# Three middle levels of a blocked triangular inverse, done as 32x32 products on the diagonal instead of 64x64 products

## The chip, the cores and the metric

The kernel runs on one core of a Trainium2 chip. The metric is the device time of one execution in microseconds; lower is better. Engines are named as the profile names them: PE (TensorE, matmuls), PEld (its weight loads), DVE (VectorE), ACT (ScalarE), POOL (GpSimd), SP (SyncE).

## The reference

A two-layer decoder trunk over 512 tokens of width 1024 in float32. The change lies in layer 0, in the RWKV-7 time mix of its mixer: 8 heads of dimension 64, each with a recurrent 64x64 state.

```
def step(state, inp):
    r_t, w_t, k_t, v_t, kk_t, a_t = inp
    s_kk = jnp.einsum('bhij,bhj->bhi', state, kk_t)
    state = (state * w_t[:, :, None, :]
             - s_kk[..., None] * (kk_t * a_t)[:, :, None, :]
             + v_t[..., None] * k_t[:, :, None, :])
    return state, jnp.einsum('bhij,bhj->bhi', state, r_t)
...
_, y = lax.scan(step, state0, xs)
```

The rest of the trunk (four SwiGLU blocks, sliding-window and forgetting attention, gated embeddings, norms) is the same in both kernels.

## The kernel before

The scan is computed in 8 chunks of C = 64 tokens (NC = 8). Within a chunk the steps depend on each other through a unit triangular 64x64 matrix, one for each head and chunk, whose inverse is needed. It is built by doubling: after level L the inverse of every diagonal block of 2^(L+1) tokens is complete. Level 0 is elementwise; levels 1 to 5 (LEVELS = 6) each take three products per matrix: X = A_level' M, then M X and its transposed twin, which are subtracted from M and from its transpose. `a_lev` holds the part of A that level L adds, cut out by a mask; its blocks have 2^(L+1) tokens, so 8, 16 and 32 at levels 2, 3 and 4, and 64 at level 5.

The 8 heads go through as two halves h = 0 and 1 of four heads, and each half as two pairs q = 0 and 1. For one q there are 16 matrices (8 chunks, 2 heads): even chunks lie on partitions 0 to 63, odd chunks on 64 to 127, so a "product" of one q is a call of `tokens_to_tokens` (L1866) with 16 matmuls of 64x64 by 64x64 in float32, alternating between the upper left and the lower right quarter of the PE array. The profile records a float32 matmul as two LDWEIGHTS and two MATMULs. In this document "product" always means such a group of 16 matrices.

`xs(h, level)` (L1927) issues the two X products (q = 0, 1) into `rb(q, 2)`. ACT copies each to `m_x` (`x_copied`, L2101, L2106). `ms(h, level)` (L1937) issues for each q the product M X into `rb(q, 3)` and its twin into `rb(q, 0)`; DVE subtracts them from `m_x` and `mt_inv` (`level_done`, L2239, with L2243 and L2248). POOL makes `a_lev` of the next level once X of this one is done (`a_level`, L2434, L2440). So a level is six products on PE.

All engines run code whose order is written out by hand, without loops in this part. On PE, work of another kind stands between the levels. For h = 0 it is the front of the second half: between levels 2 and 3 `ss` (L1639, 16 small matmul records), between 3 and 4 `rk_summed` (L1648, 4 records of 512 columns), and behind level 4 `kq_turned` (L1604, 8 records), then level 5. For h = 1 it is the tail of the first half: `yz(0, 1)` (L1862, 32 records) in level 2, `g(0)` (L2015, 4 records of 512 columns) in level 3, and `y_turned(0)` behind level 4. After level 5 come `w_and_e`, `gq`, `hs` and `yc` (L1875, L1888), then the sequential product `z` over the chunks.

The weights of the big layers don't move in this part; the data queues are quiet from 541 to 660 us.

Of the kernel before, what the change touches and what calls it, by code (L numbers as in the profile page):

```python
# [36 lines left out]
C = 64  # L37
NC = T // C
LEVELS = 6
# [66 lines left out]
def trunk(nc, dram, out, stages=STAGES):  # L106

    ctx = ExitStack()
    with ctx:
        def sb(name, shape, dt=F32, stack=ctx):  # L110
            return stack.enter_context(nc.sbuf_tensor(name, shape, dt))
# [57 lines left out]
        x = sb("x", [P, DT, T])  # L169
# [121 lines left out]
        def placed(kib, name, shape):  # L291

            at(kib)
            return view(name, shape)
# [16 lines left out]
        m_x = placed(XN + 16, "m_x", [P, 2, 2, NC, C])  # L311
        mt_inv = placed(XN + 24, "mt_inv", HEADS_BY_TOKEN)
        a_lev = placed(XN + 28, "a_lev", HEADS_BY_TOKEN)
# [99 lines left out]
        R, steps_of = {}, {}  # L413
# [798 lines left out]
        def even_tensor(pe, st):  # L1212
# [89 lines left out]
            for tile, part, which in sorted(between, key=lambda item: item[0]):  # L1302
                groups(done, min(tile, EVEN_JOBS * DT))
                done = max(done, min(tile, EVEN_JOBS * DT))
                part(*which)
            groups(done, EVEN_JOBS * DT)
            rwkv_tensor(pe, st)

        def even_scalar(act, st):
# [237 lines left out]
        def seen(e, name, h, q):  # L1547

            steps = steps_of[name]
            e.wait_ge(R[name], 2 * (h * len(steps) + steps.index(name)) + q + 1)  # L1550

        def level_seen(e, name, h, level, q):

            e.wait_ge(R[name], 2 * (h * (LEVELS - 1) + level - 1) + q + 1)
# [18 lines left out]
        def rb(q, k):  # L1573
            return bank[4 * q + k]
# [21 lines left out]
        def of_chunk(c):  # L1596
            return slice(c % 2 * C, (c % 2 + 1) * C)

        def of_head(hh):
            return slice(hh * HD, (hh + 1) * HD)  # L1600
# [246 lines left out]
        def rwkv_tensor(pe, st):  # L1847
# [18 lines left out]
            def tokens_to_tokens(dst, operands, parts=1, part=0, chunks=range(NC)):  # L1866


                for i in range(chunks[0] // 2, (chunks[-1] + 1) // 2):
                    for pair in (((2 * i, 0), (2 * i + 1, 1)), ((2 * i, 1), (2 * i + 1, 0))):  # L1870
                        for k, (lhsT, rhs) in enumerate(operands):
                            for c, hh in pair:
                                j = 2 * i + hh
                                at = ((j - chunks[0]) * parts + part) * C
                                mm = nc.tensor.matmul(dst[of_chunk(c), at:at + C], lhsT(j, of_chunk(c)),  # L1875
                                                      rhs(j, of_chunk(c)), start=k == 0,
                                                      stop=k == len(operands) - 1)
                return mm

            def tokens_to_dims(dst, operands, parts=1, part=0):  # L1880


                for i in range(NC // 2):
                    for pair in (((2 * i, 0), (2 * i + 1, 1)), ((2 * i, 1), (2 * i + 1, 0))):
                        for k, (lhsT, rhs) in enumerate(operands):
                            for c, hh in pair:
                                j, at = 2 * i + hh, (i * parts + part) * C
                                mm = nc.tensor.matmul(dst[c % 2][of_head(hh), at:at + C], lhsT(j, of_chunk(c)),  # L1888
                                                      rhs(j, of_chunk(c)), start=k == 0,
                                                      stop=k == len(operands) - 1)  # L1890
                return mm
# [35 lines left out]
            def xs(h, level):  # L1927
                for q in range(2):
                    level_seen(pe, "a_level", h, level, q)
                    if level == 1:  # L1930
                        seen(pe, "m0", h, q)
                    else:
                        level_seen(pe, "m", h, level - 1, q)
                    tokens_to_tokens(rb(q, 2), [(lambda j, t: a_lev[t, q, j], lambda j, t: m_x[t, q, 0, j])]
                                     ).then_inc(R["x"], 1)

            def ms(h, level):  # L1937
                for q in range(2):
                    level_seen(pe, "x_copied", h, level, q)
                    if level == 1:  # L1940
                        seen(pe, "mt0", h, q)
                    else:
                        level_seen(pe, "mt", h, level - 1, q)
                    if level + 1 < LEVELS:
                        tokens_to_tokens(rb(q, 3), [(lambda j, t: mt_inv[t, q, j], lambda j, t: m_x[t, q, 1, j])]
                                         ).then_inc(R["mx"], 1)
                    else:
                        pe.sem_inc(R["mx"], 1)
                    tokens_to_tokens(rb(q, 0), [(lambda j, t: m_x[t, q, 1, j], lambda j, t: mt_inv[t, q, j])]
                                     ).then_inc(R["mxt"], 1)  # L1950

            def w_and_e(h):
                for q in range(2):
# [12 lines left out]
            def gq(h):  # L1966
                for q in range(2):
                    seen(pe, "we_copied", h, q)
                    for part, src in enumerate((btok[h], am2[h])):
                        mm = tokens_to_dims((rb(q, 3), rb(q, 0)), [(lambda j, t: m_x[t, q, 0, j],  # L1970
                                                                    lambda j, t: src[t, q, j])], 2, part)
                    mm.then_inc(R["gq"], 1)

            def hs(h):
                for q in range(2):
                    tokens_to_dims((rb(q, 1), rb(q, 2)),
                                   [(lambda j, t: ktok[h][t, q, j], lambda j, t: vtok[h][t, q, j]),
                                    (lambda j, t: btok[h][t, q, j], lambda j, t: m_x[t, q, 1, j])]
                                   ).then_inc(R["h"], 1)
# [50 lines left out]
            f(0)  # L2030
            front[0]()
            xs(0, 1)
            front[1]()
            ms(0, 1)
            front[2]()
            xs(0, 2)
            ms(0, 2)
            front[3]()
            xs(0, 3)
            ms(0, 3)  # L2040
            front[4]()
            xs(0, 4)
# [1058 lines left out]
```

## Time and profile before

| | |
|---|---|
| median of three runs | 2158.17 us (2155.11, 2158.17, 2158.19) |
| profiled execution | 2155.7 us, its span 2153.9 us |
| PE matmul busy | 2096.7 us, 97% of the span, 15226 records |
| DVE, ACT, POOL busy | 1425.3, 857.1, 740.6 us |
| levels 1 to 5, both halves | about 542 to 583 and 611 to 645 us |

A row of the profile with "xN" counts N instructions. Busy time of PE is modelled from matmuls that overlap, so a busy PE can also be one that waits between short matmuls. In the granted clock 1.00 is 2.4 GHz and 0.50 is 1.2 GHz. "issue" is time in which an engine waited for nothing that the profile shows. The DMA queues q8 and q14 of the kind "instruction" carry the engines' programs, not data.

### The profile page before, as it was taken

The page shows a single profiled execution, that of the slowest core. Times are in us where ns is not written, and L with a number is a line of the kernel's source. Part 1 is how long each engine was busy: PE and PEld are TensorE (multiplying, and loading weights), DVE is VectorE, ACT ScalarE, POOL GpSimd, SP SyncE. Part 2 cuts the span into 40 slices and gives each one's busy share as a digit, 9 for nine tenths or more (in the row PEclk, how much of TensorE's full clock was granted, in tenths as well). Part 3 has the DMA queues.
Part 4 walks back from the last instruction along what each step waited for, and adds up shares of the span by engine and source line. Part 5 has one row for each costly group of instructions (what it writes and reads, how often), then busy time and mean ns, then how long its engine had stood idle before and what let it go on. Part 6 is the DMA issues. An engine that isn't in the chain of part 4 may idle for free.

```text
span 2153.9 us, 37864 instructions
## 1 busy us (share of the span) xinstructions
PE 2096.7 (97%) x15226; PEld 1817.6 (84%) x15226; DVE 1425.3 (66%) x1747; ACT 857.1 (40%) x1157; POOL 740.6 (34%) x648
## 2 busy tenths in 40 slices
PE   7999999998989999999999999999999999999998
PEld 6989898777887898989778899997677689898977
DVE  6847576667855785757768665667666677565774
ACT  5424243443323343334444343434444344343444
POOL 3323244435541223323332141433333322332332
PEclk9999999999999999999999999999999999999999
DMA  5333333221002433333342333324223233333332
GB/s 157 89 108 102 95 89 90 87 59 40 4 4 63 115 98 99 102 104 95 92 127 79 99 98 98 108 71 126 78 78 97 59 104 93 108 92 105 94 99 81
DMA packets 366507, 192.95 MB, mean 90 GB/s; under 512 B 11039, under 2 KB 363409, under 8 KB 366369
## 3 DMA queue, kind: packets, MB, share of 16 engines
q1 hardware_dynamic: 364128, 185.11, 30.8%
q0 software_dynamic: 2224, 5.86, 0.9%
q8 instruction: 103, 1.69, 0.3%
q14 instruction: 36, 0.29, 0.0%
q10 hardware_dynamic: 16, 0.00, 0.0%
HBM read 188.81 MB, written 2.13 MB: 89 GB/s over the span
## 4 chain that ended last, share of the span: by engine, by line
PE 88%; DVE 6%; ACT 2%; issue 2%; POOL 1%; DMA 0%; ACTq 0%; SPq 0%; DVEq 0%; POOLq 0%
PE bank L466 13%; PE bank L468 13%; PE bank L467 13%; PE bank L628 11%; PE bank L629 11%; PE bank L630 11%; PE bank L1875 2%; PE bank L2522 2%; DVE w_lo L456 2%; PE bank L2524 2%; PE bank L2523 2%; PE bank L1230 1%; PE bank L1232 1%; PE bank L1231 1%; PE bank L2539 1%
## 5 line engine op out<-in xcount | busy, mean ns | idle before, releaser
L456 DVE TENSOR_TENSOR w_lo<-w_raw,w_hi 128x2048 fp32r<-128x2048 f32 (+3 forms) x191 | 391.4, 2049 | 149.2 <-ACT w_hi L451 148.2
L451 ACT CAST w_hi<-w_raw 128x2048 fp32r<-128x2048 f32 (+3 forms) x193 | 283.5, 1469 | 397.4 <-PE bank L630 160.1
L614 POOL TENSOR_TENSOR sums<-w_raw 128x512 f32<-128x512 f32 x68 | 94.7, 1393 | 768.5 <-DMA w_raw<-in_ffn_w_gu_dram 511.5
L466 PE MATMUL bank<-h_hi,w_hi 128*128 128x512 f32 x704 | 275.5, 391 | 1.7 <-DVE w_lo L456 1.5
L467 PE MATMUL bank<-h_hi,w_lo 128*128 128x512 f32 x704 | 274.2, 389 | 0.0
L468 PE MATMUL bank<-h_lo,w_hi 128*128 128x512 f32 x704 | 274.1, 389 | 0.0
L970 DVE SCALAR_TENSOR_TENSOR x<-bank,x 128x512 f32<-128x512 f32 (+1 forms) x96 | 66.3, 690 | 166.7 <-PE bank L468 165.6
L466 PEld LDWEIGHTS bank<-h_hi,w_hi 128*128 128x128 f32 x704 | 132.2, 188 | 34.6 <-issue 4.8
L628 PE MATMUL bank<-t_hi,s_hi 128*128 128x256 f32 x544 | 154.5, 284 | 1.8 <-issue 1.8
L468 PEld LDWEIGHTS bank<-h_lo,w_hi 128*128 128x128 f32 x704 | 132.2, 188 | 27.7
L628 PE MATMUL bank<-xn_hi,w_hi 128*128 128x256 f32 x544 | 154.4, 284 | 0.0
L467 PEld LDWEIGHTS bank<-h_hi,w_lo 128*128 128x128 f32 x704 | 132.2, 188 | 26.2
L628 PE MATMUL bank<-t_hi,w_hi 128*128 128x256 f32 x544 | 154.0, 283 | 0.0
L629 PE MATMUL bank<-t_hi,w_lo 128*128 128x256 f32 x544 | 154.0, 283 | 0.0
L630 PE MATMUL bank<-t_lo,w_hi 128*128 128x256 f32 x544 | 153.9, 283 | 0.0
L629 PE MATMUL bank<-xn_hi,w_lo 128*128 128x256 f32 x544 | 153.9, 283 | 0.0
L630 PE MATMUL bank<-t_lo,s_hi 128*128 128x256 f32 x544 | 153.9, 283 | 0.0
L629 PE MATMUL bank<-t_hi,s_lo 128*128 128x256 f32 x544 | 153.9, 283 | 0.0
L630 PE MATMUL bank<-xn_lo,w_hi 128*128 128x256 f32 x544 | 153.9, 283 | 0.0
L466 PE MATMUL bank<-xn_hi,w_hi 128*128 128x512 f32 x328 | 131.3, 400 | 10.6 <-DVE w_lo L3028 5.7
L467 PE MATMUL bank<-xn_hi,w_lo 128*128 128x512 f32 x328 | 128.7, 392 | 0.0
L468 PE MATMUL bank<-xn_lo,w_hi 128*128 128x512 f32 x328 | 128.6, 392 | 0.0
(386 smaller groups left out, 5448.8 us busy)
## 6 DMA issues: line engine op xcount, KB each, us to landing
w_raw<-in_ffn_w_gu_dram SPq DMA_DIRECT2D x176, 512.0 KB, 5.1
w_raw<-in_ffn_w_down_dram SPq DMA_DIRECT2D x128, 256.0 KB, 3.1
w_raw<-in_ffn_w_down_dram SPq DMA_DIRECT2D x64, 192.0 KB, 3.2
w_raw<-in_even_w_in_dram SPq DMA_DIRECT2D x40, 256.0 KB, 3.3
w_raw<-in_ple_w_gate_dram SPq DMA_DIRECT2D x16, 512.0 KB, 3.8
w_raw<-in_fox_w_in_dram SPq DMA_DIRECT2D x16, 512.0 KB, 5.1
w_raw<-in_even_w_out_dram SPq DMA_DIRECT2D x16, 256.0 KB, 3.5
w_raw<-in_fox_w_in_dram SPq DMA_DIRECT2D x16, 256.0 KB, 4.4
```

Of the source, the lines that this page charges most:

```text
L451: nc.scalar.copy(w_hi[slot][:, 0:tiles], w_raw[slot][:, 0:tiles]).then_inc(w_hi_ready, 1)
L456: nc.vector.tensor_tensor(w_lo[slot][:, 0:tiles], w_raw[slot][:, 0:tiles], w_hi[slot][:, 0:tiles].bitcast(F32), ALU.subtract).then_inc(w_r ...
L466: nc.tensor.matmul(dst, w[0], hi[:, k], start=k == 0, stop=False)
L467: nc.tensor.matmul(dst, w[1], hi[:, k], start=False, stop=False)
L468: last = nc.tensor.matmul(dst, w[0], lo[:, k], start=False, stop=k == tiles - 1)
L614: nc.gpsimd.tensor_tensor(sums[:, 0:4], w[:, 8:12], w[:, 12:16], ALU.add).then_inc(sums_made, 1)
L628: nc.tensor.matmul(dst, w[0][:, k], b[0][:, k], start=k == 0, stop=False)
L629: nc.tensor.matmul(dst, w[1][:, k], b[0][:, k], start=False, stop=False)
L630: last = nc.tensor.matmul(dst, w[0][:, k], b[1][:, k], start=False, stop=k == 3)
L970: return nc.vector.scalar_tensor_tensor(x[:, ds(j)], bank[2 * slot][:], 0.5, x[:, ds(j)], ALU.mult, ALU.add)
L1875: mm = nc.tensor.matmul(dst[of_chunk(c), at:at + C], lhsT(j, of_chunk(c)), rhs(j, of_chunk(c)), start=k == 0, stop=k == len(operands) - 1)
L2522: nc.tensor.matmul(dst, hi, xn_hi[:, k], start=k == 0, stop=False)
```

## The change

At levels 2, 3 and 4 the matrices multiplied are zero outside their two 32x32 diagonal blocks. There each 64x64 matmul is replaced by two 32x32 matmuls, one for each block. The four blocks of two matmuls lie on partitions 0, 32, 64 and 96 and so on four diagonal pieces of the PE array. The 32x32 blocks off the diagonal are no longer written; they hold the zeros that level 1, still a full product, left in the three PSUM banks. Levels 1 and 5 are as before, and so are all instructions of the other engines.

```diff
+            def quarters(dst, lhsT, rhs):
+                H = C // 2
+                for i in range(NC // 2):
+                    for pair in (((2 * i, 0), (2 * i + 1, 1)), ((2 * i, 1), (2 * i + 1, 0))):
+                        for c, hh in pair:
+                            for b in range(2):
+                                j, r = 2 * i + hh, slice(c % 2 * C + b * H, c % 2 * C + (b + 1) * H)
+                                cols = slice(b * H, (b + 1) * H)
+                                mm = nc.tensor.matmul(dst[r, j * C + b * H:j * C + (b + 1) * H],
+                                                      lhsT(j, r)[:, cols], rhs(j, r)[:, cols],
+                                                      start=True, stop=True)
+                return mm
+
+            def level_product(level, dst, lhsT, rhs):
+                if 1 < level < LEVELS - 1:
+                    return quarters(dst, lhsT, rhs)
+                return tokens_to_tokens(dst, [(lhsT, rhs)])
...
-                    tokens_to_tokens(rb(q, 2), [(lambda j, t: a_lev[t, q, j], lambda j, t: m_x[t, q, 0, j])]
-                                     ).then_inc(R["x"], 1)
+                    level_product(level, rb(q, 2), lambda j, t: a_lev[t, q, j], lambda j, t: m_x[t, q, 0, j]
+                                  ).then_inc(R["x"], 1)
...
-                        tokens_to_tokens(rb(q, 3), [(lambda j, t: mt_inv[t, q, j], lambda j, t: m_x[t, q, 1, j])]
-                                         ).then_inc(R["mx"], 1)
+                        level_product(level, rb(q, 3), lambda j, t: mt_inv[t, q, j], lambda j, t: m_x[t, q, 1, j]
+                                      ).then_inc(R["mx"], 1)
...
-                    tokens_to_tokens(rb(q, 0), [(lambda j, t: m_x[t, q, 1, j], lambda j, t: mt_inv[t, q, j])]
-                                     ).then_inc(R["mxt"], 1)
+                    level_product(level, rb(q, 0), lambda j, t: m_x[t, q, 1, j], lambda j, t: mt_inv[t, q, j]
+                                  ).then_inc(R["mxt"], 1)
```

## Rows read from the trace of the kernel before

**Rows 1.** The page, parts 1 and 4: busy time, chain by engine.
```profile
PE 2096.7 (97%) x15226; PEld 1817.6 (84%) x15226; DVE 1425.3 (66%) x1747; ACT 857.1 (40%) x1157; POOL 740.6 (34%) x648
...
PE 88%; DVE 6%; ACT 2%; issue 2%; POOL 1%; DMA 0%; ACTq 0%; SPq 0%; DVEq 0%; POOLq 0%
```

**Rows 2.** Busy time by stretch: levels 2 to 4 of each half.
```profile
core 0: us, PE busy (x) PEld busy (x) DVE busy (x) ACT busy (x) POOL busy (x), PEclk, DMA share, GB/s
551.70:575.96 24.26, 22.81 (x597) 21.18 (x597) 24.26 (x35) 4.58 (x10) 14.12 (x10) 0.93 0.01 3
618.98:639.57 20.59, 19.86 (x619) 18.27 (x615) 12.61 (x22) 7.62 (x13) 7.51 (x6) 1.00 0.02 4
```

**Rows 3.** PE in order of time: three of the four products of ms(1, 2).
```profile
621.31 1.10 PE L1875 MATMUL bank<-m_x,mt_inv 64*64 64x64 f32 x32
622.25 1.10 PE L1875 MATMUL bank<-mt_inv,m_x 64*64 64x64 f32 x32
623.18 1.10 PE L1875 MATMUL bank<-m_x,mt_inv 64*64 64x64 f32 x32
```

**Rows 4.** PE in order of time: gq of h = 0, four 64x64 pieces.
```profile
588.70 0.69 PE L1888 MATMUL bank<-btok,m_x 64*64 64x64 f32 x32 [0.37 <-ACT m_x L2114]
589.22 0.65 PE L1888 MATMUL bank<-am,m_x 64*64 64x64 f32 x32
```

**Rows 5.** Who PE waited for, 541 to 660 us: total, times, longest.
```profile
PE bank L1875 <- issue: 2.5, 2, 1.3
...
PE bank L1888 <- issue: 0.6, 2, 0.4
```

**Rows 6.** Busy time by stretch, columns as in rows 2: stretches between issue waits.
```profile
587.36:590.57 3.21, 2.40 (x145) 2.13 (x137) 1.93 (x4) 1.21 (x4) 0.00 (x0) 1.00 0.03 8
590.57:594.02 3.45, 2.31 (x128) 2.17 (x128) 0.99 (x6) 1.30 (x4) 2.66 (x3) 1.00 0.02 5
...
652.42:655.87 3.45, 2.14 (x128) 2.00 (x128) 1.47 (x6) 1.29 (x4) 0.00 (x0) 1.00 0.02 5
...
621.95:625.63 3.68, 3.68 (x133) 3.68 (x130) 3.58 (x8) 0.85 (x2) 0.72 (x1) 1.00 0.02 4
```

**Rows 7.** DMA, 590.57 to 594.02 us: GB/s in 40 slices; packets, MB, share.
```profile
GB/s 0 0 0 0 0 0 0 0 0 0 0 0 190 0 0 0 0 0 0 0 0 0 0 0 0 0 0 0 0 0 0 0 0 0 0 0 0 0 0 0
...
q8 instruction: 1, 0.02, 1.7%
```

**Rows 8.** DMA, 652.42 to 655.87 us; its GB/s row is that of rows 7.
```profile
q8 instruction: 1, 0.02, 1.6%
```

**Rows 9.** DMA, 541 to 660 us.
```profile
q8 instruction: 25, 0.41, 1.5%
```

**Rows 10.** Busy time by stretch, columns as in rows 2: 541 to 660 us.
```profile
541.00:660.00 119.00, 107.78 (x3264) 99.03 (x3262) 78.84 (x132) 38.24 (x78) 48.48 (x37) 0.97 0.02 4
```

**Rows 11.** DMA, 587.36 to 590.57 us.
```profile
q8 instruction: 1, 0.02, 2.6%
```

**Rows 12.** Groups by form, 618.98 to 639.57 us: other engines' work per level.
```profile
L2440 POOL TENSOR_TENSOR a_lev<-am,masks 128x512 f32<-128x512 f32 x6 | 7.5, 1273 | 13.0 <-PE bank L1875 13.0
...
L2243 DVE TENSOR_TENSOR m_x<-m_x,bank 128x512 f32<-128x512 f32 x6 | 4.1, 681 | 1.9 <-PE bank L1875 1.9
L2106 ACT COPY m_x<-bank 128x512 f32<-128x512 f32 x6 | 3.5, 585 | 13.0 <-PE bank L1875 13.0
```

**Rows 13.** The chain in order of time, h = 1 around g(0): start, us, what.
```profile
627.08 1.93 PE bank L2015 x4
...
631.66 1.16 DVE tail_n L2300 x2
...
633.56 1.15 PE bank L1875 x32
```

**Rows 14.** PE in order of time: X products of h = 0, levels 3 and 4.
```profile
561.05 3.58 PE L1875 MATMUL bank<-m_x,a_lev 64*64 64x64 f32 x64 [1.40 <-POOL a_lev L2440]
...
570.21 2.08 PE L1875 MATMUL bank<-m_x,a_lev 64*64 64x64 f32 x64
```

**Rows 15.** Busy time by stretch, columns as in rows 2: around 561 us.
```profile
560.00:565.00 5.00, 3.95 (x84) 3.95 (x85) 5.00 (x11) 0.91 (x2) 3.78 (x4) 0.66 0.01 3
```

## The prediction, made before the changed kernel ran

> **What bounds the kernel now.** I read the page first. PE has work for 97% of the span, and the chain that ended last is 88% PE [rows 1], so time won or lost on PE shows. But the busy share says nothing on what limits PE where its matmuls are short. So I cut out the two stretches in which the changed products run, levels 2 to 4 with the work between them: 24.26 us for h = 0 and 20.59 us for h = 1, 44.85 us together [rows 2]. PE is busy in 94% and 96% of them. DVE is busy all of the first (24.26 of 24.26 us), but in the second only 12.61 us. So a faster PE would find DVE in its way in the first half, and a slower PE lengthens both.
>
> In order of time, a product of 32 records takes 0.93 us and they follow without a gap [rows 3]. That is 16 rounds of two records, one on each quarter of the array, 58 ns a round. The reader is to see in [rows 4] that two more quarters can be kept busy in the same time: 32 records there start within 0.52 us, four in 65 ns.
>
> Then the odd thing. In the waits of PE there are four that no engine ends, the longest 1.3 us, all in L1875 and L1888, 3.1 us in sum [rows 5]. They stand just where PE runs on four quarters. I marked off the stretch from one to the next. The stretch between two such waits holds exactly 128 matmuls and 128 weight loads, 256 instructions, and takes 3.45 us, once in each half [rows 6]. In each there is exactly one packet on the queue that carries the programs, of 0.02 MB [rows 7, 8]. Over 119 us there are 25 such packets of 0.41 MB in all [rows 9] for 3264 + 3262 instructions of PE [rows 10]: 261 to a packet, 63 bytes each. So PE's program comes in blocks of 256 instructions, a block at a time, and in these stretches PE ran dry. The nearest row without a wait is as telling: 621.95 to 625.63 holds 263 instructions, give or take records lost, and took 3.68 us [rows 6]. The levels as they are run at about the pace at which blocks arrive.
>
> **What a block costs.** In the dry stretch the packet starts in slice 13 of 40, 1.08 us after the block was opened, takes 1.7% of 16 engines' 3.45 us, which is 0.94 us, and PE goes on 1.43 us after it landed [rows 7]. So one block is requested when the one before it is opened, and none further ahead. 0.94 us is a quick packet: the 25 took 1.5% of 16 x 119 us, 1.14 us on average [rows 9], and one took 2.6% of 16 x 3.21, 1.34 us [rows 11]. I take 1.08 + 1.14 + 1.43 = 3.65 us for 256 instructions. The bounds: 3.45, the two dry stretches themselves, and 1.08 + 1.34 + 1.43 = 3.85.
>
> The Trainium skill, page "Runtime: NRT & Kernel Launch", section "Instruction fetch mechanics", states the same blocks of 256 instructions, and that the next is fetched while the current one runs; but it calls the cost of crossing a block "mostly hidden". By that rule nothing below would be added, and the change would go as the first rival. The waits of rows 5 go against it here.
>
> **The change part by part.** Removed: nothing that another engine does, no wait, no transfer. Per product 16 matmuls of 64 columns become 32 of 32 columns. In records that is 32 MATMULs and 32 LDWEIGHTS before (the count of [rows 3], and as many loads), 64 and 64 after: 128 instructions in place of 64. There are 2 halves x 3 levels x 6 = 36 such products, so 36 x 64 = 2304 instructions more, nine blocks.
>
> (a) The work of a product in the array. The trace has no 32x32 matmul. There are 64 records on four pieces, 16 rounds as before. If a round shrinks with its columns it is 29 ns, 0.47 us a product; if it does not, it is the 58 to 65 ns of [rows 3, 4], 0.93 to 1.04 us. Which of the two does not matter for the sum, because two products are one block, and a block takes 3.65 us to arrive: the array is hidden up to 1.83 us a product. Only if the four pieces did not overlap would it show (a rival).
>
> (b) The supply. The stretch of h = 0 has 18 products of 128, 32 instructions of `ss` and 8 of `rk_summed`: 2344 instructions. Counted back in steps of 256 instructions from the dry boundary at 590.57, a block ends 16 instructions into this stretch, at 551.93. From there boundaries fall every 3.65 us: nine blocks to instruction 2320, 551.93 + 9 x 3.65 = 584.8, and 24 instructions more end level 4 at 585.0, in place of 575.96: +9.0 us. `ss` and `rk_summed` (1.9 us each) fit into the blocks they stand in, since beside `rk_summed` there is some 1 us of other work in its block.
>
> The stretch of h = 1 has 18 x 128 + 64 + 8 = 2376 instructions. The 4.5 blocks added by h = 0 shift the boundaries by half a block: the first falls on instruction 112, and the boundary before it lies 144 instructions ahead of the stretch, some 2.1 us (64 instructions in 0.93 us), at 616.9 on the old clock. So the first is passed at 616.9 + 3.65 = 620.55. Eight more blocks end at 649.75, at instruction 2160. The last 216 instructions run at the array's pace, 1.25 us between the 0.85 and 1.6 of (a): 651.0 in place of 639.57, +11.4 us. `y_turned(0)` passes, then level 5 meets a boundary at 653.4 after 24 instructions, where it would have been at 652.3: +1.1 us. Together +12.5 us.
>
> (c) What lies beside. In a level of 768 instructions (11 us) POOL needs 2 x 1.27, DVE 4 x 0.68 and ACT 2 x 0.585 us [rows 12]: all three are covered where the level took 5.6 before, and covered better now. The one longer path is g(0), ACT, DVE, then x(1, 4): from the end of g at 629.0 to 633.56, 4.55 us [rows 13]. g(0) now ends near 635, so x(1, 4) could begin at 639.6; the supply lets it begin no earlier than about 640. Cover is thin there, 0.5 us, and if g were later it would cost what it is late. In h = 0, DVE's 24.26 us of work now has 33 us.
>
> (d) Behind the levels. The dry waits in gq to yc, 3.1 us in both halves, come from four pieces at work, and remain: with the boundaries half a block later in h = 0 I count some 2 us there in place of 1.6, and the second half is back on the old boundaries, nine whole blocks on. The recurrence over the chunks and all later stages only start later. I cost this at nothing; its bound is +-1 us.
>
> (e) The PE clock. PE now stands dry for half of each block. After the idle 1.40 us before x(0, 3) the granted clock was 0.66 over 5 us [rows 14, 15], and that pair of products took 3.58 us instead of 2.08, 1.5 us more. Slow array work inside the changed products is hidden by (a) (0.93 a product at 29 ns doubled, at most 2 x 1.04). Not hidden is that of the neighbours: at half clock `rk_summed` and g(0) would each overflow their block by about 1.5 us, and the 16 transposes and the X of level 5, 4 us in each half, would add up to 2.5 us each. So between 0 and +8 us; I take nothing in the likeliest case, and leave it to the range.
>
> The sum: 9.0 + 12.5 = **+21.5 us**. Against the profiled execution's own 2155.7 us that is 2177.2. The median of the runs is 2.5 us above that execution, and two of three runs lie there, so I say **2178 us**. A measurement of this kernel tells some 0.2%, 4 us, from no change.
>
> **The rivals.**
>
> Faster: the supply does not bind, or blocks come far earlier than I read. Then a product is 0.47 us, and a level is set by POOL (2.55 us), DVE (2.7) or the path X, copy, product, subtraction, 3 x 0.47 + 0.585 + 0.68 plus waits: about 3.2 us in place of 5.6. In h = 1 that is 3 x 2.4 = 7.2 us, in h = 0 DVE, without a free moment [rows 2], gives back 0 to 2. About -8 us, 2148. It takes over when a block takes less than a third of 5.6 us, 1.87; the shortest of the dry stretches took 3.21 [rows 6]. For it speaks only that it is the plain reading of the change. Chance 0.07. (The "mostly hidden" of the Trainium skill's "Runtime: NRT & Kernel Launch", cited above, would give this case.)
>
> No change: blocks arrive every 2.5 us when PE empties them in bursts (18.4 blocks x 2.5 = 46 us against 44.85). Against it: the dry stretches were such bursts already, and in both the request went out in the same slice [rows 7, 8]. 2158; chance 0.04.
>
> Much slower: pieces of 32 rows do not overlap, or each record keeps 58 ns. 64 x 29 = 1.9 us a product would just equal the supply; 64 x 58 = 3.7 us gives 36 x 3.7 = 134 us in place of 33, +100. The four quarters of [rows 4] overlap, so I see little for it. Anything in it over 1.83 us a product adds 36 times the excess. Chance 0.05.
>
> The forecast, supply in blocks: 0.84.
>
> **How the numbers follow.** Within the forecast the block's price of 3.45 to 3.85 moves 17 to 18 blocks by 0.2 each: 2174 to 2182. If requests in a burst go out half a us earlier, 3.2 us a block, it is 2170; the clock of (e) takes it to 2190. I leave a little under the low end: 2166 to 2190 holds the forecast's whole case but a few hundredths. All that is left out is the three rivals. Slower by over 0.2%: the forecast and the much slower rival, 0.89. Within 0.2%: 0.04. Faster: 0.07.
>
> **What would show it.** In the changed profile: 15226 + 1152 = 16378 matmul records, and nine instruction packets more. In levels 2 to 4, stretches of 128 matmuls and 128 loads of 3.45 to 3.85 us, each with a wait of PE on nothing ("issue") of 1.8 to 2.7 us at its boundary, 30 to 45 us of such waits in sum where there were 3.1; the share of PE in the chain falls and that of issue rises. The two stretches take 33 and 32 us. The array's own pace can be read inside a burst: 29 or 58 ns for four records. I would be wrong if the bursts had no such waits, if blocks followed at another pace than the dry ones, or if the waits ended at an engine. A clock of 0.5 in more than one window would show (e).

## The result, and the profile after

The changed kernel takes 2182.97 us (median of four runs, 2179.58 to 2186.07) against 2158.18 us before (median of four, 2155.11 to 2158.76): a ratio of 1.0122, 95% interval 1.0107 to 1.0138. It is 24.8 us slower. Predicted were 2178 us, 19.8 above the runs shown then, and a sum of +21.5. The profiled execution of the changed kernel took 2179.58 us, its span 2177.8 us; before it was 2155.7 and 2153.9 [rows 1]. So the profiles differ by 23.9 us, and these are to be found.

The page of the changed kernel: busy time, the program's queue, the chain by engine.

```profile
PE 2097.0 (96%) x16378; PEld 1814.4 (83%) x16378; DVE 1425.5 (65%) x1747; ACT 857.2 (39%) x1157; POOL 740.6 (34%) x648
...
q8 instruction: 112, 1.84, 0.4%
...
PE 88%; DVE 6%; issue 3%; ACT 2%; POOL 0%; DMA 0%; ACTq 0%; SPq 0%; DVEq 0%; POOLq 0%
```

16378 matmul records were predicted. The queue that carries PE's program has 112 packets; before it had 103. The other engines' busy time is that of [rows 1] to 0.3 us. PE's busy time has grown by 0.3 us, but the share of issue in the chain has gone from 2% to 3%.

What PE waited for in the changed kernel, 541 to 683 us: total, times, longest.

```profile
PE bank L1890 <- issue: 23.5, 14, 2.5
...
PE bank L1910 <- issue: 1.9, 1, 1.9
PE bank L1875 <- issue: 1.8, 2, 1.3
```

L1890 is the matmul of `quarters`. Its 14 waits on nothing are new; the other two lines answer to [rows 5]. In order of time such a wait looks like this (PE in the changed kernel, level 3 of h = 1; start, us, what, in brackets the idle time before it):

```profile
634.03 0.52 PE L1890 MATMUL bank<-m_x,mt_inv 32*32 32x32 f32 x39 [2.28 <-issue]
...
634.41 0.73 PE L1890 MATMUL bank<-mt_inv,m_x 32*32 32x32 f32 x62
635.00 0.38 PE L1890 MATMUL bank<-m_x,mt_inv 32*32 32x32 f32 x22
637.87 0.80 PE L1890 MATMUL bank<-m_x,mt_inv 32*32 32x32 f32 x42 [2.50 <-issue]
638.43 1.09 PE L1890 MATMUL bank<-mt_inv,m_x 32*32 32x32 f32 x64
```

PE stops in the middle of a product, after 22 of its 64 matmul records, at a place where the code has no wait. Between two such stops lie two products. Where PE has its program, a product of 64 records takes 0.59 us (634.41 to 635.00) in the first burst; in the second, at the lower clock, 0.86 us (638.43 to 639.29, where the next product begins).

Now I cut the changed kernel at these stops (columns as in [rows 2]): first the two whole stretches, then pieces from one resumption to a later one.

```profile
548.72:583.36 34.64, 21.87 (x1172) 18.63 (x1172) 23.76 (x36) 4.48 (x10) 17.51 (x12) 0.68 0.02 4
583.36:593.04 9.68, 9.35 (x155) 8.51 (x153) 4.55 (x7) 3.07 (x6) 0.00 (x0) 0.75 0.02 4
629.43:661.24 31.81, 18.95 (x1193) 15.64 (x1189) 12.90 (x22) 7.62 (x13) 7.49 (x6) 0.71 0.02 5
...
552.44:556.28 3.84, 1.36 (x128) 1.24 (x127) 3.50 (x7) 0.00 (x0) 2.98 (x2) 0.71 0.02 4
563.70:567.81 4.11, 1.97 (x128) 1.83 (x129) 3.67 (x3) 0.59 (x1) 2.52 (x2) 0.50 0.01 4
567.81:571.37 3.56, 1.98 (x129) 1.84 (x128) 1.38 (x2) 0.00 (x0) 0.00 (x0) 0.50 0.02 5
579.35:582.91 3.56, 1.33 (x129) 1.22 (x129) 1.28 (x2) 0.00 (x0) 1.76 (x2) 0.78 0.02 5
634.02:637.87 3.85, 1.35 (x127) 1.24 (x128) 1.28 (x2) 0.00 (x0) 0.00 (x0) 0.75 0.02 4
637.87:641.72 3.85, 1.93 (x129) 1.80 (x128) 1.38 (x2) 0.00 (x0) 0.00 (x0) 0.50 0.02 4
652.44:655.88 3.44, 1.74 (x127) 1.61 (x128) 0.51 (x1) 1.17 (x2) 2.49 (x2) 0.59 0.02 5
655.88:659.50 3.62, 1.93 (x129) 1.80 (x129) 1.38 (x2) 0.00 (x0) 0.00 (x0) 0.50 0.02 5
```

The first and third line answer to [rows 2]: 34.64 us where there were 24.26, and 31.81 where there were 20.59. PE is busy in 21.87 and 18.95 us of them. The eight short ones each hold 256 instructions, give or take records, and nothing but 32x32 products. Seven of them take 3.44 to 3.85 us, 3.67 on average (25.72 / 7; predicted 3.65). The eighth, 563.70 to 567.81, took 4.11 us, beyond the 3.85 that the prediction allowed; with it the average is 3.73. (A ninth, from 648.66, has a wait for DVE in it and comes below.) The two of 3.85 are alike although the clock was 0.75 in one and 0.50 in the other and PE was busy for 1.35 and 1.93 us: the block's arrival sets the time, not the array. Each of the long stretches has nine packets on q8. In one block (DMA of the changed kernel, 634.02 to 637.87 us, as in [rows 7]):

```profile
GB/s 0 0 0 0 0 0 0 0 0 0 170 0 0 0 0 0 0 0 0 0 0 0 0 0 0 0 0 0 0 0 0 0 0 0 0 0 0 0 0 0
...
q8 instruction: 1, 0.02, 2.2%
```

The request shows in slice 11 of 40, about 1 us after the block was opened, as in [rows 7]; the packet takes 2.2% of 16 x 3.85 us, 1.36 us. It is not always so early. In the block of 4.11 us the one packet shows in slice 17 of 40:

```profile
GB/s 0 0 0 0 0 0 0 0 0 0 0 0 0 0 0 0 159 0 0 0 0 0 0 0 0 0 0 0 0 0 0 0 0 0 0 0 0 0 0 0
```

That is 1.7 us after the block was opened, 0.6 later than in the other one, which is more than the whole excess of this block. Why the request came later there is not shown.

Where the 23.9 us lie, as lengths between the same places in PE's order:

| from, to | before | after | difference | predicted |
|---|---|---|---|---|
| start to x(0, 2) | 551.70 | 548.72 | -3.0 | 0 |
| x(0, 2) to `kq_turned` | 24.26 | 34.64 | +10.4 | +9.0 |
| `kq_turned` to w_and_e(0) | 7.49 | 9.68 | +2.2 | 0 |
| w_and_e(0) to x(1, 2) | 35.53 | 36.39 | +0.9 | 0, within 1 |
| x(1, 2) to `y_turned` | 20.59 | 31.81 | +11.2 | +11.4 |
| `y_turned` to w_and_e(1) | 6.23 | 7.16 | +0.9 | +1.1 |
| w_and_e(1) to the end | 1508.1 | 1509.4 | +1.3 | 0 |

### The profile page after: what moved, and what is told of

It is laid out like the page before. It is cut to its first block, busy times and chain, and to the rows that moved or that the text cites. A ratio compares the mean times of both kernels' runs of the same rounds, so it can differ in the third digit from the quotient of the medians.

```text
span 2177.8 us, 40168 instructions
## 1 busy us (share of the span) xinstructions
PE 2097.0 (96%) x16378; PEld 1814.4 (83%) x16378; DVE 1425.5 (65%) x1747; ACT 857.2 (39%) x1157; POOL 740.6 (34%) x648
## 4 chain that ended last, share of the span: by engine, by line
PE 88%; DVE 6%; issue 3%; ACT 2%; POOL 0%; DMA 0%; ACTq 0%; SPq 0%; DVEq 0%; POOLq 0%
PE bank L466 13%; PE bank L468 13%; PE bank L467 13%; PE bank L628 11%; PE bank L629 10%; PE bank L630 10%; PE bank L2544 2%; DVE w_lo L456 2%; PE bank L2546 2%; PE bank L2545 2%; PE bank L1890 1%; PE bank L1230 1%; PE bank L1875 1%; PE bank L1232 1%; PE bank L1231 1%
```

## The experiments

My theory is the supply: the added time is that in which blocks of 256 instructions of PE's program arrive. Its rivals here: the form, that 32x32 work on four pieces is itself slow; the carrying out, that what counts is how many instructions PE works through and not how many are brought; and the clock, that its lower level makes the loss.

### One block of two: half the array work, the instructions of before

```diff
-                            for b in range(2):
+                            for b in range(1):
```

> The changed kernel with only the upper 32x32 block of each matrix multiplied at levels 2 to 4 (the lower blocks are left out, so the output is not the reference's): 64 instructions a product, as before, each of them a 32x32 one. Supply in blocks: the 2304 extra instructions are gone, so the levels run at the old pace of 1.5 blocks a level (5.5 us) and the time is that of the kernel before within 4 us, 2154 to 2162, although the clock may fall as it did after the change. Array (32x32 pieces are slow or need switching): half of the 24.8 us stay, about 2170. The clock alone: PE idles even more, so the full +20 us or so stay, about 2178. Plain array work as the bound before: 8 us faster, 2150.

Measured: 2157.44 us (2155.38 to 2161.26) against 2154.89 before on that chip, ratio 1.001 (1.0001 to 1.002). The two stretches of this kernel, columns as in [rows 2]:

```profile
555.56:576.30 20.74, 19.23 (x597) 16.11 (x597) 20.74 (x33) 3.44 (x6) 13.01 (x9) 0.67 0.01 3
618.94:639.85 20.91, 18.81 (x616) 15.51 (x612) 12.63 (x22) 7.54 (x13) 7.51 (x6) 0.64 0.01 3
```

With 32x32 pieces but 64 instructions a product, h = 1 takes what it took before (20.91 and 20.59 us), and h = 0, where DVE is busy throughout (20.74 of 20.74), is 3.5 us shorter. Two readings follow. 32x32 work is not slow in itself, which speaks against the form. And the lower clock is not the loss as long as the array has little to do: it was 0.67 and 0.64 here, as low as in the changed kernel, against 0.93 and 1.00 before. What is above before lies ahead of the stretch: x(0, 2) starts at 555.56, 3.9 us later, behind code that is unchanged.

### The instructions of after around the work of before

Ahead of each 64x64 matmul of levels 2 to 4 stands one of a single column, so that a product has 128 instructions.

```diff
+                        for width in ((1, C) if padding else (C,)):
+                            for c, hh in pair:
...
+                                mm = nc.tensor.matmul(dst[first:first + width, at:at + width],
+                                                      lhsT(j, of_chunk(c))[:, 0:width],
+                                                      rhs(j, of_chunk(c))[:, 0:width], start=True, stop=True)
```

> The kernel before with its full 64x64 products, and in levels 2 to 4 one more matmul of a single column ahead of each (its result is overwritten), so 128 instructions a product and 2304 more in all, with no 32x32 matmul. Supply in blocks: as slow as the changed kernel, 2176 to 2184, with stretches of 256 instructions between waits that nothing ends, 3.45 to 3.85 us each; if the clock holds better because PE is busier, some 2 to 6 us less than the changed kernel. Array: a one-column matmul costs at most some 0.3 us a product, 36 x 0.3 = 11 us, and no such waits, about 2169. Clock alone: it does not fall, 2158 to 2162.

Measured: 2273.53 us (2271.72 to 2275.1), ratio 1.0548 (1.0532 to 1.0564): +119 us, and not what the supply would give. PE in order of time, a product of this kernel (the next one starts at 562.34):

```profile
558.08 4.34 PE L1888 MATMUL bank<-m_x,mt_inv 64*1 64x1 f32 x64
```

and 64 records of it at either clock, columns as in [rows 2]:

```profile
551.63:554.70 3.07, 3.07 (x64) 2.25 (x64) 3.07 (x6) 1.08 (x4) 0.00 (x0) 1.00 0.02 5
558.08:562.34 4.26, 4.26 (x66) 3.04 (x64) 1.73 (x2) 0.59 (x1) 4.07 (x3) 0.50 0.00 0
```

A product takes 4.26 us instead of 0.93 [rows 3], so the array work no longer hides under a block (two products are 8.5 us), and 36 x 3.33 = 120 us is about the whole loss. The padding was no cheap instruction: the work changes between 64x1 and 64x64 some 16 times a product. Part of the 3.33 us belongs to the clock, which had fallen to 0.50. At the full clock the padded product took 3.07 us, 2.14 more than 0.93. At half clock a plain product takes 1.76 us (548.89 to 550.65 in the kernel with four pieces, below), and the padded one 2.50 more. So a change cost 0.13 us at the full clock and 0.16 at half, the single-column matmuls included, which the run doesn't separate. The Trainium skill, page "TensorEngine Tiling (Array Packing)", section "Key Properties", says that changing the tiling mode drains TensorE. It gives no price; the run is in line with it, if 64x1 and 64x64 are two modes, which no run here shows. As a test of the supply the run says nothing, and all three of the times forecast for it were too low.

### One program of 64 instructions, carried out twice

```diff
+                with pe.Fori(0, 2):
+                    for i in range(NC // 2):
+                        for pair in (((2 * i, 0), (2 * i + 1, 1)), ((2 * i, 1), (2 * i + 1, 0))):
+                            for c, hh in pair:
+                                j, r = 2 * i + hh, slice(c % 2 * C, c % 2 * C + H)
...
+                    mm.then_inc(count, 1)
```

> The 64 instructions of the one-block product put in a loop of two passes (the same blocks are computed twice, the lower blocks left out, so the output is not the reference's): PE carries out 128 instructions a product as in the changed kernel, but only 64 and a few register instructions have to be brought. Supply in blocks: no more of it than in the kernel before; the array work is about 1 us a product, as before; so the time of the kernel before plus 36 taken branches at 0.05 to 0.3 us, 2158 to 2170. Instruction dispatch or array as the cause: 128 instructions carried out cost what they cost in the changed kernel, about 2180 or more.

Measured: 2182.35 us (2180.9 to 2186.25), ratio 1.0125 (1.011 to 1.0141), as slow as the change. By the time alone the carrying out would have won. The profile of this kernel says otherwise; its two stretches, columns as in [rows 2]:

```profile
556.13:592.94 36.81, 36.81 (x1173) 33.86 (x1173) 23.21 (x33) 3.51 (x6) 16.49 (x12) 0.56 0.01 2
636.52:667.23 30.71, 30.67 (x1192) 27.33 (x1189) 12.80 (x22) 7.62 (x13) 7.57 (x6) 0.71 0.01 3
```

and PE in order of time:

```profile
575.32 1.90 PE L1891 MATMUL bank<-m_x,mt_inv 32*32 32x32 f32 x64
577.02 1.90 PE L1891 MATMUL bank<-mt_inv,m_x 32*32 32x32 f32 x64
```

The dry waits are gone, all of them: PE is busy in 36.81 of 36.81 us. But only two pieces are at work at a time, so a product is 32 rounds of two records instead of 16 of four, and at the clock of 0.5 each takes 53 ns, 1.70 us a product. At the full clock, in h = 1, a product of this kernel takes 1.1 to 1.3 us, so in this kernel the lower clock makes a good part of the time. My edit put a second bound in place of the first. My forecast of the time failed, and the time can't tell the two theories apart; a loop had to be made that keeps all four pieces.

### The same with four pieces

```diff
+                with pe.Fori(0, 2):
+                    for i in range(NC // 4):
...
+                                for b in range(2):
...
+                    mm.then_inc(count, 1)
```

> Four pieces of the array as in the changed kernel, but of each product only the first 8 of the 16 matrices, in a loop of two passes (the other 8 are left out, so the output is not the reference's). PE carries out 128 instructions a product, all on the four 32x32 pieces, and only some 67 have to be brought. Supply in blocks: none of the changed kernel's waits in the levels; a product takes 0.53 us at full clock and 0.85 at half, plus a branch of 0.1 to 0.2 us, so the levels are no slower than before: 2148 to 2162. Carrying out 128 instructions, or the 32x32 pieces, as the cause: as the changed kernel, about 2180.

Measured: 2164.32 us (2160.71 to 2165.24) against 2153.92 before on that chip, ratio 1.0043 (1.0027 to 1.006). Stretches, waits of PE and q8 in the second stretch of this kernel:

```profile
555.87:579.99 24.12, 22.17 (x1174) 18.00 (x1173) 23.50 (x33) 3.51 (x6) 15.95 (x11) 0.86 0.01 3
622.83:645.83 23.00, 20.59 (x1192) 16.33 (x1189) 12.71 (x22) 7.62 (x13) 7.53 (x6) 0.85 0.01 3
```

```profile
PE bank L1892 <- issue: 1.5, 9, 0.2
```

```profile
q8 instruction: 4, 0.07, 1.0%
```

This decides. PE carries out as many instructions as in the changed kernel (16378 records), in the same form and order of pieces; only half of them are brought, four packets in the stretch instead of nine. The 23.5 us of waits shrink to nine of at most 0.2 us at the loops (4.0 us of such waits stay in the products that are as before, where there were 3.1), and the stretches take 24.12 and 23.00 us instead of 34.64 and 31.81. In order of time this kernel's products follow each other:

```profile
626.67 0.96 PE L1892 MATMUL bank<-mt_inv,m_x 32*32 32x32 f32 x64
627.74 0.95 PE L1892 MATMUL bank<-m_x,mt_inv 32*32 32x32 f32 x64
```

1.07 us from the one to the next, 128 instructions, is 8 ns an instruction, where the changed kernel took 14. So the rival of the carrying out falls. The loop has its own price: the changed kernel's burst does such a product in 0.59 us at the same clock, so the two ends of a pass cost some 0.24 us each, more than the waits show. The time itself missed my forecast of 2148 to 2162 by 2.3 us, and is 18 us below the rival's. The +10.4 us of the median are not in the levels (+2.3 us for both stretches). In the profiled execution 4.2 us are ahead of x(0, 2), where the code is unchanged and the clock was at half:

```profile
548.89 1.97 PE L1876 MATMUL bank<-m_x,mt_inv 64*64 64x64 f32 x32
550.65 1.92 PE L1876 MATMUL bank<-mt_inv,m_x 64*64 64x64 f32 x32
```

A product of level 1, 0.93 us at the full clock, takes 1.76 us there. Another 1.5 us are in level 5 of h = 1, and 1.8 behind.

### Half as many instructions more

```diff
-                            for b in range(2):
+                            for b in range(2 - i % 2):
```

> The changed kernel with the lower 32x32 block multiplied for only half of the matrices (the other lower blocks are left out, so the output is not the reference's): 96 instructions a product, half of the 2304 added ones. Supply in blocks, worked out as in the prediction with 3.67 us a block: (18 x 96 + 40) / 256 = 6.9 blocks or 25.3 us in place of 24.3 for h = 0, 7.0 blocks or 25.8 us in place of 20.6 for h = 1, so +6 us, and up to +3 for the clock: 2160 to 2165, less than half of the full change's 25. A cost of each added 32x32 matmul (array, dispatch): half of it, +12.4, 2167.

Measured: 2165.81 us (2164.66 to 2166.26), ratio 1.0054 (1.0037 to 1.0071). The two stretches of this kernel:

```profile
549.22:574.89 25.67, 19.36 (x884) 16.73 (x885) 24.66 (x36) 4.41 (x10) 15.24 (x11) 0.73 0.02 4
619.36:645.73 26.37, 18.51 (x904) 14.87 (x901) 12.71 (x22) 7.62 (x13) 7.50 (x6) 0.70 0.01 4
```

25.67 and 26.37 us, where counting blocks gave 25.3 and 25.8. The rival, a price for each added instruction, would put half of the changed kernel's excess into each stretch, 29.5 and 26.2 us. So h = 0 speaks for the blocks, by 3.8 us, and h = 1 can't tell the two apart. Nor can the time: it lies 0.8 us above my range and 1.2 below the rival's 2167. The whole is +11.9 us and the stretches are +7.2; the rest is again in `kq_turned` and level 5 of both halves (9.39 and 8.43 us for 7.49 and 6.23) and behind.

### One half at a time

```diff
-                if 1 < level < LEVELS - 1:
+                if h == 0 and 1 < level < LEVELS - 1:
```

and the same with `h == 1`.

> 32x32 products for h = 0 alone. Supply in blocks: the prediction's +9.0 us, and 2 to 4 more for neighbours at half clock, as the changed kernel's trace shows at the start of w_and_e (593.0 for 583.5 us with levels that began 3.0 us earlier, +12.6): 2164 to 2168. Anything that costs the same for every added instruction: half of 25, 2167; so what tells is the sum with the second half, and that h = 1 in this kernel keeps its old length.

> 32x32 products for h = 1 alone, where PE set the pace already. Supply in blocks: +12 to +13 us, 2167 to 2168, and with the first half's loss it adds up to the 25 us of the whole change; no more than 2 us lost or won where the two halves meet.

Measured: 2167.32 us (2166.23 to 2168.75), ratio 1.0062 (1.0045 to 1.0079), +13.4 us for h = 0 alone; 2170.99 us (2170.17 to 2172.91), ratio 1.0083 (1.0066 to 1.01), +17.1 us for h = 1 alone. Together 30.5, while both at once cost 24.8. The first is what was forecast; the second lies 3 us above its forecast, and the 5.7 us between the sum and the whole are more than the 2 I allowed. The stretches of the first kernel, then that of h = 1 in the second and two blocks in it:

```profile
552.02:584.98 32.96, 21.53 (x1173) 17.94 (x1172) 23.84 (x33) 4.14 (x9) 17.14 (x12) 0.71 0.02 4
630.75:651.50 20.75, 20.01 (x619) 18.41 (x615) 12.62 (x22) 7.62 (x13) 7.51 (x6) 1.00 0.02 4
```

```profile
616.88:651.27 34.39, 21.30 (x1192) 17.34 (x1188) 12.88 (x22) 7.62 (x13) 7.61 (x6) 0.59 0.01 4
...
631.15:639.81 8.66, 7.00 (x254) 4.30 (x254) 3.33 (x7) 3.53 (x6) 1.27 (x1) 0.66 0.01 4
```

The half that isn't changed keeps its time (20.75 and 20.59 us). The changed h = 1 takes 34.39 us when h = 0 is as before, and 31.81 when it isn't: the added 4.5 blocks of h = 0 shift where its boundaries fall. One place where it shows is g(0), which at the lower clock takes 3.7 us (631.93 to 635.64) of two blocks; these two took 8.66 us, 1.36 more than 2 x 3.65. So a count of blocks holds to a block or so, and the alignment is worth some 3 us either way. That it is the alignment is read from these two traces; no run moved the boundaries alone, and the clock differs too, 0.59 against 0.71.

### The other way round: fewer instructions elsewhere

If the supply bounds this part, taking instructions from it gains. In the kernel before, `w_and_e` and `gq` multiply one stationary matrix with two moving ones, each in a matmul of its own; here the two moving matrices are read by one matmul of 128 columns. Levels 2 to 4 are as before.

```diff
-                        for part, src in enumerate((kf0[h], kf1[h])):
-                            mm = tokens_to_tokens(rb(q, 1 + half), [(lambda j, t: mt_inv[t, q, j],
-                                                                     lambda j, t: src[t, q, j])], 2, part, chunks)
...
+                flat = t[rows, at:at + C]
+                return bass.AP(tensor=flat.tensor, offset=flat.offset,
+                               ap=[list(flat.ap[0]), [gap, 2], [1, C]])
...
+                                mm = nc.tensor.matmul(rb(q, 1 + half)[of_chunk(c), at:at + 2 * C],
+                                                      mt_inv[of_chunk(c), q, j],
+                                                      kf_both[h](of_chunk(c), (q * NC + j) * C),
+                                                      start=True, stop=True)
```

> The kernel before with fewer instructions for the same work, outside the inverse: in w_and_e and gq, where one stationary matrix meets two moving matrices of 64 columns, one matmul of 128 columns takes the place of two of 64 (512 instructions less, levels unchanged). Supply in blocks: the waits that nothing ends in gq to yc (3.1 us) go or shrink by half or more, 1.5 to 3 us faster, 2155 to 2157, and w_and_e itself keeps its time. If the supply does not bind there: no change, and the waits stay. If wide columns run slower than two narrow: slower.

Measured: 2152.04 us (2149.96 to 2155.18) against 2154.89, ratio 0.9984 (0.9975 to 0.9993). The parts from w_and_e(0) to x(1, 2) and from w_and_e(1) to the last `y_turned`, in this kernel:

```profile
580.76:614.46 33.70, 29.55 (x912) 28.00 (x914) 17.95 (x41) 7.58 (x19) 16.89 (x14) 0.95 0.02 4
641.63:668.86 27.23, 25.91 (x537) 21.09 (x537) 11.10 (x33) 7.50 (x20) 0.00 (x0) 1.00 0.01 2
```

The same parts took 35.53 and 28.58 us before, so 1.8 and 1.4 us are won for 512 instructions, two blocks, and its dry waits are 1.4 us in sum instead of 3.1. So the waits account for 1.7 of the 3.2 us. `w_and_e`, which I expected to keep its time, is some 0.3 us shorter in each half (3.34 us to the first matmul of `gq`, 3.68 before); that part of the gain no wait shows, and it is not shown to be the supply. This version beats both kernels, by less than the 0.2% that the prediction called telling, but with an interval that ends below 1.

## Why the prediction was right

**(a) the array under the blocks**: right. In a burst a product takes 0.59 us at the full clock and 0.86 at the lower one, between the 0.47 and 0.93 allowed. The much slower rival, pieces that don't overlap, is out.

**(b) the supply**: right, and shown by one run that keeps the executed instructions and halves those brought. A dry block took 3.73 us (3.65 taken, 3.45 to 3.85 allowed; one of eight took 4.11), h = 1 came to +11.2 (11.4) and level 5 behind it to +0.9 (1.1). h = 0 came to +10.4 where I had 9.0, and the blocks show where. Between the short ones shown above the changed kernel's stretch has two pieces of two blocks each:

```profile
556.28:563.70 7.42, 7.05 (x254) 6.95 (x255) 3.50 (x9) 0.59 (x1) 4.16 (x4) 0.50 0.02 4
571.37:579.35 7.98, 6.14 (x254) 3.75 (x255) 6.70 (x8) 1.17 (x2) 6.08 (x5) 0.80 0.02 4
```

In the first stands `ss`, in the second `rk_summed`, and PE in order of time shows both slower than before:

```profile
558.07 3.63 PE L1639 MATMUL bank<-head_ones,bk 128*128 128x2 f32 x16
...
571.72 2.08 PE L1648 MATMUL bank<-act_out,head_ones 128*128 128x512 f32 x2
...
575.02 1.35 PE L1890 MATMUL bank<-m_x,a_lev 32*32 32x32 f32 x128
```

3.56 us to the next product for `ss`, 3.3 for `rk_summed`, where I had 1.9 each and said that they fit into their blocks. For `ss` that held: its two blocks took 7.42 us, 0.1 more than 2 x 3.65. The two with `rk_summed` took 7.98, 0.7 more. The block between them, which holds no other work, is the one of 4.11 us with the late request, 0.5 more. These 1.3 us are nearly the whole miss of h = 0, and 0.5 of them have no cause shown.

In h = 1 the right sum is made of terms that missed on both sides. PE ran dry for the first time 4.6 us into the stretch, where I had 5.2 (1.57 us to the first boundary and 3.65 for the block). The last piece, from the last resumption at 659.50, took 1.74 us where I had 1.25 and at most 1.6, at the lower clock. The +0.9 us of level 5 has the number of the boundary that I counted there, but PE does not wait at it:

```profile
661.24:663.13 1.89, 1.89 (x10) 1.56 (x8) 1.43 (x2) 0.00 (x0) 0.00 (x0) 0.50 0.00 0
```

The eight transposes of `y_turned` took 1.89 us at the lower clock, 1.02 before, and that is the whole 0.9. They cover the time until the block was there, so which of the two would have made it alone can't be told: this part is right by luck.

**(c) the other engines**: right. Their busy time is unchanged, and in the 31.81 us of h = 1 PE waited for DVE once, 1.5 us in x(1, 4), the place whose thin cover was named. That wait lies in a block that took 3.79 us from one resumption to the next (648.66 to 652.45), so it cost some 0.1. All other waits in the stretch are on nothing.

**(d) behind the levels**: +0.9 us from w_and_e(0) to x(1, 2), inside the bound of 1. The later stages took 1.3 us more than taken.

**(e) the clock**: the term of the sum that was mis-sized. I took 0 and kept 0 to 8 for the range. Behind level 4 of h = 0, PE in order of time shows it bare; first the kernel before, then the changed one:

```profile
575.96 1.09 PE L1604 MATMUL bank<-ident,kr 128*128 128x128 f32 x8
576.98 2.08 PE L1875 MATMUL bank<-m_x,a_lev 64*64 64x64 f32 x64
```

```profile
583.36 1.97 PE L1604 MATMUL bank<-ident,kr 128*128 128x128 f32 x8
585.26 1.97 PE L1875 MATMUL bank<-m_x,a_lev 64*64 64x64 f32 x32
```

The eight transposes took 1.90 us instead of 1.02, in line with half the clock, and the stretch to w_and_e(0) 9.68 us at 0.75 of the clock instead of 7.49. So (e) cost 2.2 us there and up to 0.8 in `ss` and `rk_summed`: some 3.0 us in place of 0. What I said of an overflow of 1.5 us holds for no such piece in the changed kernel: g(0) took 3.3 us there (643.35 to 646.67), and its two blocks 6.94 us (641.72 to 648.66), less than 2 x 3.65. With h = 1 alone it came, 1.36 us. That PE waits 23.5 us and not the 30 to 45 I named has the same cause and two more: slow array work fills part of a wait, `ss`, `rk_summed` and g(0) fill others whole, and boundaries pass under them unseen.

Added to the sum of 21.5 these 3.0 us, the 0.5 of the late request and the 2.2 of the parts behind (0.9 and 1.3) make 27; the start of the stretch, 3.0 us earlier, brings it to 24. That start is behind unchanged code and I didn't foresee it: over the profiles of these kernels x(0, 2) starts anywhere between 548.72 and 556.13 us, later where the clock stood at half before it (0.50 from 548.89 to 552.36 us in the loop of four; 0.84 over 500 to 520 us in the kernel before, 0.93 in the changed one). What makes it fall there was not tested, and the clock's own price could not be isolated, since no edit here sets it. That the prediction's +21.5 stands so near the measured +24.8 is thus partly two unforeseen terms of opposite sign.

**The rule of the page**: the Trainium skill, "Runtime: NRT & Kernel Launch", "Instruction fetch mechanics", calls the crossing of a block mostly hidden. The blocks of 256 are as it says; the crossing was bare by up to 2.5 us here, 23.5 us in sum. The measurement decides.

## What to carry to other kernels

Where matmuls are short, count instructions, not columns: here PE's program came at 256 instructions in 3.4 to 4.1 us, some 14 ns each and 29 ns for a load and its matmul, and cutting a matmul into two smaller ones doubled the price however little the array had to do. The sign in a trace is a wait of the engine on nothing, at even counts of instructions and in the middle of a group, with one packet on the program's queue in between. Work of another kind hides such blocks, and the way out is fewer instructions: one matmul that reads two operands won 2.9 us here. A loop over the same instructions took the waits away too, but it was tried on half of the matrices alone, and it gained nothing on the kernel before.

## What the runs showed of the hardware that was not expected

- Going from 64x64 to 64x1 matmuls and back cost 0.13 us a change at the full clock and 0.16 at half (16 changes in a product of 3.07 us instead of 0.93, and of 4.26 instead of 1.76), with the single-column matmuls in it.
- The granted clock fell to the lower of its two levels, 1.2 GHz, not only where PE stood idle: in the loop with two 32x32 pieces PE was busy in all of 36.81 us, and the clock there was 0.56 on average. In the padded kernel it was 0.50 over a product of 4.26 us in which PE was busy throughout. With the 64x64 pieces of gq it stayed at 1.00 [rows 6] beside dry waits.
- The end of a pass of a loop over code that had just run cost PE some 0.24 us ((1.07 - 0.59) / 2), of which the profile shows at most 0.2 as a wait, against waits of up to 2.5 us for a block that had to be brought.
